# Two attentions of a two-block model: one row-maximum instruction over both heads of a unit instead of one for each head

**Profile.** One profiled execution on the slowest core, in us unless ns is written; L12 is line 12 of the kernel. 1 busy time (PEld: TensorE's weight loads), 2 busy tenths in 40 slices (PEclk: granted clock), 3 DMA queues, 4 the chain that ended last, 5 costly groups with the idle time before them and its releaser, 6 DMA issues.

```text
span 2069.5 us, 26323 instructions
## 1 busy us (share of the span) xinstructions
PE 2041.3 (99%) x10186; PEld 1670.1 (81%) x10194; DVE 1198.5 (58%) x1715; ACT 814.0 (39%) x1326; POOL 19.4 (1%) x43
## 2 busy tenths in 40 slices
PE   9999999999999999999999999999999999999998
PEld 8866778888888888877888888888886688888886
DVE  5778645454445356456574755764426857476475
ACT  4258242332212233245542433452426854243243
POOL 1000000000000000000000000000000000000000
PEclk9999999999999999999999999999999999999999
DMA  7210413322222222321323222232221032322222
GB/s 253 104 41 9 146 41 102 111 86 98 102 102 84 101 101 84 110 97 47 112 74 110 102 92 91 101 112 72 102 102 41 2 112 72 112 94 89 102 101 71
DMA packets 38117, 190.69 MB, mean 92 GB/s; under 512 B 4472, under 2 KB 12824, under 8 KB 18528
## 3 DMA queue, kind: packets, MB, share of 16 engines
q1 hardware_dynamic: 36240, 183.34, 25.1%
q0 software_dynamic: 1568, 5.65, 1.1%
q10 hardware_dynamic: 208, 0.33, 0.1%
HBM read 184.64 MB, written 2.11 MB: 90 GB/s over the span
## 4 chain that ended last, share of the span: by engine, by line
PE 92%; DVE 4%; ACT 2%; issue 1%; DVEq 1%; DMA 1%; SPq 0%; ACTq 0%
PE bank L439 26%; PE bank L440 26%; PE bank L441 26%; PE bank L1503 2%; PE bank L525 1%; PE bank L530 1%; PE bank L526 1%; PE bank L1473 1%; PE bank L1490 1%; PE bank L2521 1%; DVE w_lo L387 1%; PE bank L2513 1%; PE bank L1724 0%; ACT w_hi L372 0%; PE bank L2029 0%
## 5 line engine op out<-in xcount | busy, mean ns | idle before, releaser
L372 ACT ACTIVATE w_hi<-w_raw 128x2048 fp32r<-128x2048 f32 (+3 forms) x165 | 302.2, 1832 | 721.1 <-PE bank L441 681.6
L439 PE MATMUL bank<-a_hi,w_hi 128*128 128x512 f32 (+1 forms) x1424 | 546.8, 384 | 0.0
L441 PE MATMUL bank<-a_hi,w_lo 128*128 128x512 f32 (+1 forms) x1424 | 544.0, 382 | 0.0
L440 PE MATMUL bank<-a_lo,w_hi 128*128 128x512 f32 (+1 forms) x1424 | 544.0, 382 | 0.0
L387 DVE TENSOR_TENSOR w_lo<-w_raw,w_hi 128x2048 fp32r<-128x2048 f32 (+3 forms) x165 | 361.0, 2189 | 256.3 <-ACT w_hi L372 256.3
L441 PEld LDWEIGHTS bank<-a_hi,w_lo 128*128 128x128 f32 x1424 | 267.7, 188 | 52.3
L439 PEld LDWEIGHTS bank<-a_hi,w_hi 128*128 128x128 f32 x1424 | 267.8, 188 | 51.9 <-issue 0.8
L440 PEld LDWEIGHTS bank<-a_lo,w_hi 128*128 128x128 f32 x1424 | 267.8, 188 | 50.6
L439 PE MATMUL bank<-w_hi,big_halves 128*128 128x512 f32 x384 | 150.2, 391 | 0.3 <-DVE w_lo L387 0.3
L441 PE MATMUL bank<-w_hi,big_halves 128*128 128x512 f32 x384 | 149.5, 389 | 0.0
L440 PE MATMUL bank<-w_lo,big_halves 128*128 128x512 f32 x384 | 149.5, 389 | 0.0
(11 more groups left out here) (387 smaller groups left out, 2618.7 us busy)
## 6 DMA issues: line engine op xcount, KB each, us to landing
w_raw<-in_w_fu SPq DMA_DIRECT2D x44, 1024.0 KB, 4.8
w_raw<-in_w_up SPq DMA_DIRECT2D x16, 1024.0 KB, 4.8
w_raw<-in_w_down SPq DMA_DIRECT2D x16, 1024.0 KB, 4.8
w_raw<-in_w_fd SPq DMA_DIRECT2D x16, 1024.0 KB, 4.8
w_raw<-in_w_fd SPq DMA_DIRECT2D x8, 768.0 KB, 4.2
w_raw<-in_w_rqk SPq DMA_DIRECT2D x4, 1024.0 KB, 5.3
w_raw<-in_w_rvg SPq DMA_DIRECT2D x4, 1024.0 KB, 4.9
w_raw<-in_w_gate SPq DMA_DIRECT2D x4, 1024.0 KB, 4.7
```

Of the source, the lines that this page charges most:

```text
L372: act.activation(dst[0][:, cols], raw[slot][:, cols], ACT.Copy).then_inc(hi_half_ready.sem if half == 0 else hi_ready.sem, 1)
L439: pe.matmul(out, w[0], x[0], start=first, stop=False)
L440: pe.matmul(out, w[0], x[1], start=False, stop=False)
L441: return pe.matmul(out, w[1], x[0], start=False, stop=last)
```

**Starting point.**

| what | value |
|---|---|
| median of three runs | 2074.1 us |
| span of the profiled execution | 2069.5 us |
| TensorE busy, whole span | 2041.3 us, 99% |
| VectorE busy, whole span | 1198.5 us, 58% |
| ScalarE busy, whole span | 814.0 us, 39% |
| row maxima (L1537), both attentions | 128 instructions, median 484 ns, 132.9 to 1645.2 us |
| first attention, 164 to 174 us: TensorE, VectorE, ScalarE busy | 9.97, 9.09, 9.50 of 10 us |
| second attention, 1610 to 1620 us: the same | 9.84, 8.71, 9.10 of 10 us |

**Task.**

```python
# first block: 8 heads of 64, 2 groups of keys; the 16 selected blocks are all 8 there are,
# and the window is as long as the sequence, so both of these are causal attentions:
p_s = jax.nn.softmax(jnp.where(smask, ss, NEG), axis=-1)
o_s = jnp.einsum('gqhk,gqkd->qghd', p_s.astype(dt), v_sel)
p_w = jax.nn.softmax(jnp.where(wmask[None, :, None, :], sw, NEG), axis=-1)
o_w = jnp.einsum('gqhk,kgd->qghd', p_w.astype(dt), v_win)
o = gi[..., 0:1] * o_c + gi[..., 1:2] * o_s + gi[..., 2:3] * o_w
...
# second block: 16 heads of 64
logits = jnp.einsum('bqhd,bkhd->bhqk', qi, k).astype(jnp.float32)
logits = logits + (ci[..., :, None] - c[..., None, :])
logits = jnp.where(mask, logits, -jnp.inf)
p = jax.nn.softmax(logits, axis=-1)
return jnp.einsum('bhqk,bkhd->bqhd', p.astype(v.dtype), v)
```

**Modification.** The eight PSUM banks are now allocated as four pairs, with the same eight banks as views of them. VectorE takes one maximum instruction for a unit: it reads both banks of the pair (128 partitions x 2 x w) and writes both columns of neg_max. It counts its signal up once for a unit instead of twice, and both exponentials wait for that one signal. Where a unit from the fourth on waits for earlier exponentials to have read the column that it overwrites, it waits for both heads at once.

```diff
-        bank = [top.enter_context(nc.psum_tensor(f"bank{i}", [P, 512], F32)) for i in range(8)]
+        bank_pair = [top.enter_context(nc.psum_tensor(f"bank_pair{i}", [P, 2, 512], F32)) for i in range(4)]
+        bank = [bank_pair[i // 2][:, i % 2, :] for i in range(8)]
...
                 def maximum(u):
                     w = (u % U + 1) * P
                     dve.wait_ge(scores_ready.sem, b_s + u + 1)
-                    for e in range(2):
-                        if u >= 3:
-                            dve.wait_ge(probs_ready.sem, b_p + 2 * u + e - 5)
-                        dve.tensor_reduce(column(neg_max, u, e), score_bank[2 * (u % 2) + e][:, 0:w], AX_X, ALU.max,
-                                          negate=True).then_inc(max_ready.sem, 1)
+                    if u >= 3:
+                        dve.wait_ge(probs_ready.sem, b_p + 2 * u - 4)
+                    dve.tensor_reduce(neg_max[u % 3][:, :], bank_pair[u % 2][:, :, 0:w], AX_X, ALU.max,
+                                      negate=True).then_inc(max_ready.sem, 1)
...
                     for e in range(2):
-                        act.wait_ge(max_ready.sem, b_m + 2 * u + e + 1)
+                        act.wait_ge(max_ready.sem, b_m + u + 1)
...
-            for t in (max_ready, probs_ready, weighted, probs_turned, probs_copied):
+            max_ready.n += units
+            for t in (probs_ready, weighted, probs_turned, probs_copied):
                 t.n += 2 * units
```

**Effect.** Change in run time: +0.19%.

| | before | after |
|---|---|---|
| median of 15 runs each, us | 2074.35 (2071.64 to 2077.48) | 2076.76 (2074.80 to 2079.04) |
| ratio of the times | | 1.0019, 95% interval 1.0013 to 1.0026 |
| span of the profiled execution, us | 2069.5 | 2077.2 |
| up to the first scores of the first attention, us | 131.56 | 134.85 |
| first attention: first scores to last values, us | 69.93 | 72.51 |

The account below looks back on a forecast made before the run. TensorE was taken to set the end, waiting in step with ScalarE once per pair. 3.2 us for 16 pairs plus 1.3 us for the 512-key unit and filling made 2074.1 + 4.5 = 2078.6 us, range 2073.0 to 2085.0 us.

Parts of the forecast that it names:

- The path and its first term: 512-key scores wait on the 256-key unit's exponentials: first exponential 0.27 us later, less 0.07 us saved, net 0.2 us a pair.
- The length of the joint maximum: On VectorE, about 1.04 ns an element: 0.68 us for the 256-key unit, 1.21 us for the 512-key unit.
- The number of pairs that pay: Over both attentions, 16 pairs each start the 512-key scores 0.2 us later, making 3.2 us.
- The filling: Filling of both attentions' pipelines, claimed to add 0.5 us.
- The 512-key unit in the running pipeline: Its exponentials start 0.53 us later, mostly into ScalarE's slack; some 0.1 us a pair reaches TensorE in the first attention.
- The sum: Whole kernel: 3.2 us for the pairs plus 1.3 us together, so 4.5 us slower.
- The rival: VectorE paces the pairs; 0.07 us saved on 64 units gives 4.5 us, 2069.6 us; over 0.2% faster had chance 0.08.

**Why the prediction was right, and where its sum was not.**

**The main cause.** A pair of heads has four units, of 128, 256, 384 and 512 keys, and in each unit one joint maximum now serves both heads. It makes the first head's exponential wait until the second head has been reduced too. In the 256-key unit this goes straight to TensorE, because the scores of the 512-key unit wait for the second exponential of the 256-key unit. In the traces the distance from pair to pair grew from 8.21 to 8.42 us in the first attention and from 9.16 to 9.37 us in the second. With the 256-key unit alone taking one maximum for each head again, the second attention was back at 9.12 to 9.16 us; with the 256-key unit alone joint, the distances were 8.48 and 9.43 us. With the 256- and 512-key units back at one maximum for each head, the kernel took 0.9996 of the time before (interval 0.9986 to 1.0006). That the wait costs, and not the instruction over two banks, a kernel with two maxima and one signal for both shows: its distances were 8.54 and 9.49 us, longer than with the joint instruction.

**The outcome that it held likeliest: just missed.** The prediction gave a slowdown of over 0.2% a chance of 0.53 and a change within 0.2% one of 0.39. The measured 0.19%, with an interval of 0.13% to 0.26%, lies at the border between them, on the side of the second.

**The path and its first term: right.** The prediction said that the 512-key scores would start 0.2 us later in each pair. Each distance grew by 0.21 us. In the second attention 0.20 to 0.21 us of it stand at the 512-key scores in each pair from the third to the seventh, and in the first attention in three of these five pairs. It also said that this comes from a 0.27 us later first exponential less 0.07 us saved at the 128-key unit. When only the 256-key unit was joint, and nothing was saved at 128 keys, the two distances grew by 0.27 us each, which is that term by itself.

**The length of the joint maximum: right.** The prediction worked out 0.68 us for two times 256 elements and 1.21 us for two times 512; the rows show 683 and 1218 ns. The slope between them is (1218 - 683) / 512 = 1.04 ns an element. The Trainium skill, VectorE: DVE Perf Modes, section "The perf-mode tier table", has tensor_reduce at one element a cycle whatever its source, and the page's specifications give 0.96 GHz, which makes, as an estimate, 1.04 ns an element; the trace's slope agrees. The same page, section "The TRN2 errata", says of sources in SBUF that one large tile pays a fixed latency once where many small tiles pay it each; here the source is PSUM, and two 128-key maxima of 0.49 us became one of 0.42 us. That saving was real, and it was less than what the wait cost.

**The number of pairs that pay: wrong.** The prediction charged 16 pairs with 0.2 us, 3.2 us. The first two pairs of each attention belong to the filling, and from the start of the eighth pair to the last values the two attentions lost only 0.06 and -0.01 us. So 5 distances in each attention pay: 1.07 + 1.04 = 2.1 us.

**The filling: under-sized.** The filling is the time from an attention's first scores to those of its third pair. The prediction gave the filling of both pipelines 0.5 us; it was (18.16 - 16.71) + (18.04 - 17.21) = 1.45 + 0.83 = 2.28 us. In the second attention the granted clock was 1.00 throughout, and the 0.83 us are joint maxima alone: the first pair's 512-key scores start 0.27 us later, the next pair's 128-key scores another 0.13 us, and its 256-key scores another 0.41 us, because they wait for the exponential of the 512-key unit, whose maximum takes 1.22 us. With the first pair's maxima taken for each head again, this filling was back at 17.22 us. With the 256-key unit alone joint it was 0.28 us longer than before, with the other three alone joint 0.55 us, and with those of 128 and 384 keys alone 0.21 us. In the first attention part of the 1.45 us is TensorE's clock: from 138 to 150 us it was granted 0.57 of full speed after the change and 0.86 before. With the 256-key unit back at one maximum for each head the clock was 0.86 as before, and this filling was 0.51 us longer than before, close to the 0.55 us of the second attention. So the joint maxima cost about as much in both, and as an estimate the clock explains the difference between the two, 1.45 - 0.83 = 0.62 us. No run separated it.

**The 512-key unit in the running pipeline: wrong.** The prediction charged the first attention 0.1 us a pair for it, on top of the 0.2 us. Under the change nothing came on top: each distance grew by the 0.21 us that the second attention shows too. The late exponentials of the 512-key unit are a second limit beside the first. In the fifth and the seventh pair of the first attention 0.13 and 0.21 us of delay stand already at the 384-key scores, which wait for the exponentials of the 128-key unit, and these come behind the late ones of the 512-key unit:

```profile
169.29 0.69 ACT L1597 ACTIVATE work<-bank_pair,neg_max 128x512 f32<-128x512 f32 x1 [0.45 <-DVE neg_max L1537]
...
172.56 0.47 PEld L1474 LDWEIGHTS bank_pair<-big_halves 64*128 64x128 f32 x6 [0.27 <-ACT work L1597]
```

What a pair loses there it no longer loses at the 512-key scores. The second limit shows alone when the first is taken away: with the 256-key unit back at one maximum for each head, two of five distances in the first attention were 8.51 and 8.46 us, and the mean was 0.08 us above before. With the 512-key unit set back as well, all were 8.15 or 8.16 us.

**The sum.** The prediction's 4.5 us stand against 4.44 us in the traces, and 3.9 us (2.7 to 5.4 us) by the ratio of the times. That they lie so close is luck. It came out through two errors of opposite sign: too much for the pairs, 3.2 + 0.8 = 4.0 us where 2.1 us were measured, and too little for the filling, 0.5 us where 2.28 us were measured, of which an estimated 0.62 us are clock. Without the clock's part the running pairs and the two fillings make 2.1 + 2 x 0.83 = 3.8 us, an estimate that fits the ratio of the times.

**The rival: fell.** It said that VectorE paces the pairs, so that 0.07 us saved on each of 64 units would make the kernel 4.5 us faster. VectorE was busy 3.1 us less, and the attentions took 4.44 us more. Its busy share was not over 87% in every stretch before either: in the windows of 10 us with running pairs it was 8.43 to 9.61 us. Where the saving did not delay an exponential that matters, in the kernel with only the 128- and 384-key units joint, it shortened the distances by 0.04 to 0.06 us a pair and moved the time by nothing that could be measured.

**What to carry to other kernels.**

Merging two instructions of a producer into one saves a start (0.07 us here) and takes away the early hand-over of the first half (0.27 us later here at 2 x 256 elements); it can pay only where the consumer is not waiting for that first half. Look for the unit whose consumer is idle with the producer as its releaser, and whose result another engine takes up at once: that unit, here one in four, sets the price. Where that wait is removed, look again, since a wider unit can hold the same loop back as a second limit.

**What the runs showed of the hardware that was not expected.**

The stretch ahead of the first attention is the same program before and after, and yet it took 3.29 us longer in the profiled execution after. The windows of 90 to 100 us, the kernel before and then after: length of the window, busy time of TensorE, its weight load, VectorE, ScalarE, GpSimd, then the granted clock, the DMA share and GB/s.

```profile
90.00:100.00 10.00, 10.00 (x92) 8.62 (x91) 8.38 (x11) 4.46 (x4) 0.00 (x0) 1.00 0.32 107
```

```profile
90.00:100.00 10.00, 10.00 (x81) 8.50 (x80) 7.75 (x10) 3.91 (x4) 0.00 (x0) 0.71 0.31 107
```

TensorE's timeline after, with a matmul at the lower level (0.50 of full speed, 1.2 of 2.4 GHz) and one past it.

```profile
91.11 4.34 PE L1757 MATMUL bank_pair<-shared,big 64*128 64x32 f32 x64
...
95.97 0.63 PE L441 MATMUL bank_pair<-a_lo,w_hi 128*128 128x512 f32 x1
...
101.02 0.39 PE L441 MATMUL bank_pair<-a_lo,w_hi 128*128 128x512 f32 x1
```

In both executions TensorE does 64 short matmuls with 32 columns each here. In the one after, the granted clock fell while the last of them ran (0.55 from 94 to 95 us) and stayed at 0.50 to 100 us, and a 512-column matmul took 0.63 us instead of 0.39 us; in the one before it stayed at 1.00. The joint maxima, which all come later, are not the reason: with only the 128- and 384-key units joint, where no loss was left, the first scores also came at 134.84 us, with a clock of 0.70 from 90 to 100 us, and with the 256-key unit alone joint at 131.75 us, with 1.00. What decides it, no run shows. The Trainium skill, TensorE: Matmul & The Clock Gate, Part 1, names the two rates, 1.2 and 2.4 GHz, and says of the matmuls that run slow at the start of a kernel that their number varies from run to run. The rows agree on the rates (granted 1.00 and 0.50), and they show by themselves that the clock can fall in one run and not in another in the middle of a kernel. A loss of 0.2% is thus of the size of this scatter, and it took the distances inside the attentions, which repeat to 0.02 us in the kernels before and after, to tell the causes apart.
